# Attention values with V as the stationary operand and spread denominators, on eight cores

**Profiler page.** The page is one execution under the profiler, slowest core; times in us unless marked ns, Lnnn a source line. Parts: engine busy times, 40 slices in busy tenths (PEclk is TensorE's granted clock), DMA queues, the critical chain, the costliest instruction groups (busy, mean ns, idle before and its releaser), DMA issues.

```text
span 1021.3 us, 13881 instructions; the slowest of 8 cores (1014.7 to 1021.3 us)
## 1 busy us (share of the span) xinstructions
PE 920.0 (90%) x5568; PEld 850.8 (83%) x5568; DVE 586.6 (57%) x909; ACT 287.1 (28%) x432; POOL 387.8 (38%) x222
## 2 busy tenths in 40 slices
PE   5689999999999999999997977999999968887892
PEld 1279999999999999999997757997675868877892
DVE  2487948586685858572417588200212377777672
ACT  3142212212222212222122154210421234545541
POOL 0276525445444535444433255320110042455540
PEclk9599999999999999999998977999755678999896
DMA  8947638464463735344421215910360253776602
GB/s 251 322 150 244 186 109 225 135 214 148 154 191 111 222 120 195 111 130 80 127 63 41 65 35 120 220 42 1 129 147 25 64 177 117 228 221 204 207 1 21
DMA packets 57884, 141.73 MB, mean 139 GB/s; under 512 B 23029, under 2 KB 26885, under 8 KB 56070
## 3 DMA queue, kind: packets, MB, share of 16 engines
q1 hardware_dynamic: 57820, 140.84, 46.3%
HBM read 139.40 MB, written 8.69 MB: 145 GB/s over the span
## 4 chain that ended last, share of the span: by engine, by line
PE 70%; DVE 13%; ACT 6%; issue 5%; DMA 3%; SPq 2%; ACTq 0%; POOL 0%; DVEq 0%
PE psum L463 16%; PE psum L465 16%; PE psum L464 16%; PE psum L469 5%; ACT Whi L447 4%; PE psum L853 3%; DMA Y<-in_x_t 2%; DVE GF L1361 2%; DVE HF L554 2%; PE psum L786 2%; PE psum L470 2%; PE psum L686 2%; PE psum L821 1%; DVE JUNK L515 1%; DVE Y L527 1%
## 5 line engine op out<-in xcount | busy, mean ns | idle before, releaser
L454 POOL TENSOR_TENSOR Wlo<-RAW,Whi 128x1024 fp32r<-128x1024 f32 (+1 forms) x93 | 242.6, 2627 | 294.4 <-ACT Whi L447 294.4
L463 PE MATMUL psum<-H,Whi 128*128 128x352 f32 x784 | 254.3, 324 | 10.1 <-POOL H L580 5.8
L465 PE MATMUL psum<-H,Wlo 128*128 128x352 f32 x784 | 253.4, 323 | 0.0
L464 PE MATMUL psum<-H,Whi 128*128 128x352 f32 x784 | 253.3, 323 | 0.0
L447 ACT ACTIVATE Whi<-RAW 128x1024 fp32r<-128x1024 f32 x110 | 111.1, 1045 | 190.8 <-PE psum L465 119.8
L463 PEld LDWEIGHTS psum<-H,Whi 128*128 128x128 f32 x784 | 148.3, 189 | 12.1 <-issue 5.6
L469 PE MATMUL psum<-H,Whi 128*128 128x260 f32 x480 | 125.1, 357 | 27.7 <-DVE GU L1355 13.9
L464 PEld LDWEIGHTS psum<-H,Whi 128*128 128x128 f32 x784 | 148.3, 189 | 0.0
L465 PEld LDWEIGHTS psum<-H,Wlo 128*128 128x128 f32 x784 | 148.2, 189 | 0.0
L469 PEld LDWEIGHTS psum<-H,Whi 128*128 128x128 f32 x480 | 97.1, 202 | 31.8 <-DVE GU L1355 15.8
L463 PE MATMUL psum<-G,Whi 128*128 128x352 f32 x352 | 115.3, 328 | 8.3 <-DVE Y L659 8.3
(11 more groups left out here) (201 smaller groups left out, 1257.9 us busy)
## 6 DMA issues: line engine op xcount, KB each, us to landing
ADAT<-in_w_ada_t SPq DMA_DIRECT2D x56, 512.0 KB, 5.7
RAW<-in_ffn_wg SPq DMA_DIRECT2D x29, 512.0 KB, 4.7
RAW<-in_ffn_wu SPq DMA_DIRECT2D x29, 512.0 KB, 6.8
RAW<-in_ffn_wd SPq DMA_DIRECT2D x25, 512.0 KB, 6.0
ADA<-in_w_ada_first SPq DMA_DIRECT2D x8, 1024.0 KB, 21.1
RAWG<-in_ffn_wg SPq DMA_DIRECT2D x9, 512.0 KB, 5.0
RAWH<-in_ffn_wu SPq DMA_DIRECT2D x9, 512.0 KB, 4.7
rows_a<-lines_a SPq DMA_DIRECT2D x32, 138.8 KB, 6.0
```

The costliest lines, as they stand in the source:

```text
L454: eng.tensor_tensor(Wlo[q % RINGS][:, 0:n], RAW[raw_slot(q)][:, 0:n], Whi[q % RINGS][:, 0:n].bitcast(F32), ALU.subtract).then_inc(split_by ...
L463: pe.matmul(out, whi, xhi, start=first, stop=False)
L464: pe.matmul(out, whi, xlo, start=False, stop=False)
L465: return pe.matmul(out, wlo, xhi, start=False, stop=last)
```

**Starting point.**

- time, median of 3 runs: 1024.45 us (1023.02 to 1024.52)
- span of the profiled execution, slowest core: 1021.3 us
- spans of the 8 cores: 1014.7 to 1021.3 us
- TensorE busy: 920.0 us (90%), 5568 matmuls
- VectorE busy: 586.6 us (57%)
- ScalarE busy: 287.1 us (28%)
- TensorE's share of the chain that ended last: 70%
- chain, value products L853: 3%
- mean granted TensorE clock, median of each die: 0.916, 0.916

**Reference program.**

```python
def softmax_parts(s, sink):
    m = jnp.max(s, -1, keepdims=True)
    if sink is not None:
        m = jnp.maximum(m, sink)
    p = jnp.exp(s - m)
    den = jnp.sum(p, -1, keepdims=True)
    if sink is not None:
        den = den + jnp.exp(sink - m)
    return p, den, m
...
    p, den, m = softmax_parts(s, sink_b)
    o = jnp.einsum('nbhgqk,nbkhd->nbqhgd', p, vv.astype(jnp.float32))
    o = o / den[..., 0].transpose(0, 1, 4, 2, 3)[..., None]
...
    mixed = jnp.concatenate([oa.reshape(Bn, S, -1), ob.reshape(Bn, S, -1)], -1).astype(h.dtype)
    return mixed @ w_out, ...
```

**Change tried.** V becomes the stationary operand and the turned probabilities the moving one, so the output of a head is 64 features on partitions by 128 queries, two heads to a bank of 128 partitions. The turning of the outputs (`out_pe`) and the OUT buffers go. A denominator now belongs to a column, so its reciprocals are spread over 64 partitions by a product of the broadcast reciprocals with the identity (`rden_pe`, 8 products for each half, into bank 1), kept in SBUF by ScalarE (`rden_act`), and multiplied in by VectorE (`out_dve`). The first half does this at units 8 to 11, the second around unit 15 and after it. The first product of w_out waits for all the parts, the sample's among them.

```diff
             if u < NH:
-                out, cols, blocks = bank[4][:, HD * u:HD * u + HD], slice(HD * u, HD * u + HD), NB
+                t, s, cols, blocks = u // 2, u % 2, slice(HD * u, HD * u + HD), NB
             else:
                 s, t = (u - NH) // 4, (u - NH) % 4
-                out = bank[5][:, (2 * t + s) * HD:(2 * t + s + 1) * HD]
                 cols, blocks = slice(512 + HD * s, 512 + HD * s + HD), 3
+            out = bank[4 + u // NH][HD * s:HD * s + HD, t * P:(t + 1) * P]
             for i in range(blocks):
                 rows = slice(HD, P) if i == NB - 1 else slice(0, P)
-                last = pe.matmul(out, PT[u % 3][rows, i, :], V[rows, i, cols], start=(i == 0), stop=(i == blocks - 1))
+                last = pe.matmul(out, V[rows, i, cols], PT[u % 3][rows, i, :], start=(i == 0), stop=(i == blocks - 1))
             last.then_inc(pv_done, 1)
 
+        def rden_dve(dve, b):
+
+            dve.wait_ge(exp_done, NH * (b + 1))
+            if b == 1:
+                dve.wait_ge(sink_exp, 1)
+                out_step(dve, dve.tensor_tensor(DEN[:, NH:], DEN[:, NH:], ESINK[:, :], ALU.add))
+            dve.reciprocal(RDEN[:, NH * b:NH * b + NH], DEN[:, NH * b:NH * b + NH]).then_inc(rden_set, 1)
+
+        def rden_pe(pe, b):
+
+            pe.wait_ge(rden_set, b + 1)
+            if b == 0:
+                pe.wait_ge(s_read, NH)
+            else:
+                pe.wait_ge(rden_kept, 1)
+            for t in range(4):
+                for s in range(2):
+                    h = 2 * t + s if b == 0 else NH + 4 * s + t
+                    last = pe.matmul(bank[1][HD * s:HD * s + HD, t * P:(t + 1) * P], RDEN[:, h:h + 1].to_broadcast([P, HD]),
+                                     ident[:, :], start=True, stop=True)
+            last.then_inc(rden_spread, 1)
+
         def out_dve(dve, b):
 
             dve.wait_ge(pv_done, NH * (b + 1))
...
-        def out_pe(pe, b):
-            pe.wait_ge(out_normed, b + 1)
-            pe.wait_ge(s_read, 2 * NH)
-            for t in range(4):
-                src = OUT[b][:, 2 * t:2 * t + 2, :].rearrange("p h d -> p (h d)")
-                last = pe.transpose(bank[6 if b == 0 else 0][:, t * P:(t + 1) * P], src, ident[:, :])
-            last.then_inc(out_turned, 1)
...
+            dve.wait_ge(rden_kept, b + 1)
+            dve.tensor_tensor(MIXF[b][:, :, :], bank[4 + b].rearrange("p (t q) -> p t q", q=P), MIXF[b][:, :, :],
+                              ALU.mult).then_inc(out_normed, 1)
+
+        def rden_act(act, b):
+            act.wait_ge(rden_spread, b + 1)
+            act.activation(MIXF[b][:, :, :], bank[1].rearrange("p (t q) -> p t q", q=P), ACT.Copy).then_inc(rden_kept, 1)
...
                 if u % 2:
                     if u > 1:
                         values_pe(pe, u - 1)
+                    if u == 15:
+                        rden_pe(pe, 1)
                     values_pe(pe, u)
-            out_pe(pe, 0)
+                if u == 8:
+                    rden_pe(pe, 0)
             sample_values_pe(pe)
-            out_pe(pe, 1)
...
-                if u == 12:
+                if u == 8:
+                    rden_dve(dve, 0)
+                if u == 9:
                     out_dve(dve, 0)
+                if u == 11:
+                    mix_lo_dve(dve, 0)
                 if u == 14:
                     sample_norm_dve(dve)
+                    rden_dve(dve, 1)
...
                     if d == 0:
-                        pe.wait_ge(mix_lo, 2 if k < 4 else 3)
-                        pe.wait_ge(out_normed, 2)
+                        pe.wait_ge(mix_lo, 3)
```

More of the change, by code:

```diff
@@ L310, in build @@
         o = at["CB"]
-        OUT = [arena.at(f"OUT{i}", [P, NH, HD], F32, o + 2048 * i) for i in range(2)]; o += 4096
+        MIXF = [arena.at(f"MIXF{i}", [P, 4, P], F32, o + 2048 * i) for i in range(2)]; o += 4096
         SPA = arena.at("SPA", [NH, NSA], F32, o); o += 1568
@@ L367, in build @@
         sink_sum, sink_exp = sem("sink_sum"), sem("sink_exp")
-        out_normed, out_turned, mix_hi, mix_lo = (sem(x) for x in ("out_normed", "out_turned", "mix_hi", "mix_lo"))
+        rden_set, rden_spread, rden_kept, out_normed, mix_hi, mix_lo = (sem(x) for x in (
+            "rden_set", "rden_spread", "rden_kept", "out_normed", "mix_hi", "mix_lo"))
         samp_q, samp_pe, samp_exp = sem("samp_q"), sem("samp_pe"), sem("samp_exp")
@@ L881, in mix_parts @@
-        def mix_parts(b):
-            src = bank[6 if b == 0 else 0].rearrange("p (t q) -> p t q", q=P)
-            return src, H2[:, 4 * b:4 * b + 4, 0, 0:P], H2[:, 4 * b:4 * b + 4, 1, 0:P]
+            dve.wait_ge(rden_kept, b + 1)
[4 more added lines that the diff above has]
+            act.activation(MIXF[b][:, :, :], bank[1].rearrange("p (t q) -> p t q", q=P), ACT.Copy).then_inc(rden_kept, 1)
@@ L886, in sample_query, with mix_hi_act, mix_lo_dve @@
+        def mix_hi_act(act, b):
+            act.wait_ge(out_normed, b + 1)
+            act.activation(H2[:, 4 * b:4 * b + 4, 0, 0:P], MIXF[b][:, :, :], ACT.Copy).then_inc(mix_hi, 1)
+        def mix_lo_dve(dve, b):
+            dve.wait_ge(mix_hi, b + 1)
+            dve.tensor_tensor(H2[:, 4 * b:4 * b + 4, 1, 0:P], MIXF[b][:, :, :], H2[:, 4 * b:4 * b + 4, 0, 0:P].bitcast(F32),
+                              ALU.subtract).then_inc(mix_lo, 1)
         def sample_query(act):
@@ L1197, in _ @@
                     q += 1
+                if u == 8:
+                    rden_act(act, 0)
+                if u == 10:
+                    mix_hi_act(act, 0)
                 if u == 12:
                     sample_exp_act(act)
[L1200 to L1208, removed]
+                if u == 13:
+                    act.wait_ge(sink_sum, 1)
+                    act.activation(ESINK[:, :], ESINK[:, :], ACT.Exp).then_inc(sink_exp, 1)
+            rden_act(act, 1)
+            mix_hi_act(act, 1)
+            act.wait_ge(samp_ready, 1)
+            act.activation(H2[:, :, 0, P:], mixS[:, :, :], ACT.Copy).then_inc(mix_hi, 1)
             while q < PIECE_AT["ffn2_wg", 0] + RINGS:
@@ L1330, in _ @@
             out_dve(dve, 1)
[L1331 to L1338, removed]
+            sample_out_dve(dve)
+            mix_lo_dve(dve, 1)
+            dve.wait_ge(mix_hi, 3)
+            dve.tensor_tensor(H2[:, :, 1, P:], mixS[:, :, :], H2[:, :, 0, P:].bitcast(F32), ALU.subtract).then_inc(mix_lo, 1)
             dve.wait_ge(stored, 16 * 3)
```

**Predicted.** TensorE at clock 0.50 was taken to bound the stage. Without the clock, minus 7 plus 4.4 to 7.7 us came to no change worth naming; a clock rise, taken as 14 us, gave 1010 us, range 998 to 1027.

**After the run.** New time over old: 0.9689, so faster.

| | before | after |
|---|---|---|
| time, median | 1024.28 us (4 runs, 1023.02 to 1024.52) | 991.88 us (4 runs, 990.76 to 992.27) |
| span of the profiled execution, slowest core | 1021.3 us | 988.9 us |
| spans of the 8 cores | 1014.7 to 1021.3 us | 984.7 to 988.9 us |
| mean granted TensorE clock, by core | 0.912 to 0.923 | 0.950 to 0.956 |
| TensorE busy | 920.0 us, 5568 matmuls | 885.6 us, 5592 matmuls |

The ratio is 0.9689 (95% interval 0.9675 to 0.9704): faster by 3.1%, 32.4 us. Of the 32.4 us between the two profiled spans, 29.5 lie in the attention stage. The other 2.9 lie outside it; the two profiles are of different cores, and I don't attribute them. Some executions of a kernel fall into a slower state, with the cores of one die at a lower clock; ratios here compare the others alone, while the medians are over all runs.

A forecast was written before the change was run, and what follows sets the result against it.

The forecast's parts named there:

- the deciding cause: Attention stage: TensorE's granted clock decides, since without it the sum is no change worth naming; 14 us taken.
- Step 1: Attention stage: TensorE is busy for all of 740 to 750 us at clock 0.50, other engines have slack; the clock decides.
- Step 2: Attention stage: dense new value products lift the clock from 0.50; a rise near 745 us saves some 19 us, near 770 some 7.
- my picture: Attention stage: the clock is at 0.50, then the new value products lift it between 745 and 770 us; 14 us taken.
- the earliest rise: Attention stage: the clock rises near 745 us, saving some 19 of the 38 us left before 783.
- Step 3: Value products: a new record costs 0.21 us against 0.245 at the lower clock; 144 records save about 5 us.
- Step 4: Added spreading products: 16 products, 32 records at 0.21 us, cost 6.7 us, or 3.4 us at the higher clock.
- The wait for the reciprocals: Middle of the attention stage: TensorE waits about 1 us for the reciprocals.
- The sum without the clock: Attention stage, clock aside: minus 7 us plus 4.4 to 7.7 us, no change worth naming.
- The other side: Attention stage: clock stays 0.50, spreading products and waits cost more than values save, 1027 us; chance 0.17 slower by over 0.2%.

**Why the prediction was wrong.**

The prediction was 1010 us with a range of 998 to 1027; measured 991.88 us. The direction and the deciding cause were right, the size was not.

**The main cause.** The gain is TensorE's clock in the attention stage. Before, each value product moved 64 columns past 128 loaded ones, and the granted clock was 0.50 (1.2 GHz) from 726 us to the sample's score products at about 787, and on none of the eight cores did it stay up. With 128 columns moved it stayed at 1.00 (2.4 GHz) until 775 us, in the sample's products. Put into the kernel before alone, without the spreading products and the new division, the exchange of the operands gave 990.59 us (0.9686 of the time before); the rest of the change with the old products gave 1024.12 us (1.0008). So the shape of the products is the cause, and by itself the whole of it. And the wider move is enough without the smaller load: with 128 columns still loaded and 128 moved, half of them for nothing, the kernel took 992.24 us. Whether a smaller load alone would do was not run.

**Step 1, right: TensorE bounds the stage and its clock decides.** The stage shrank from 91.0 to 61.5 us, and of the 29.5 us only 12.6 lie in the value products (31.0 to 18.5 us of the chain). 19.4 lie in lines that do the same work as before: scores (10.0), turning of the probabilities (5.2), the sample's scores (2.0) and its values (2.2). The turning of the outputs, which is gone, gave 1.9, and the spreading products and the added waits took 2.1 and 2.2 back.

**Step 2, wrong, and the one that put the time outside the range: when the clock would be high.** The prediction let the clock fall at the start of the stage as before, and then rise somewhere between 745 and 770 us, worth 19 to 7 us, with 14 taken. It never fell. Up to the fall at 726 us the trace before shows a hole of 1.2 us and then the first value products, and the hole stayed in the changed kernel (1.15 us) without a fall. The question to ask of the rows at that point was which of the things just ahead of the fall the change removes; I took the fall as given. A run that made my picture true, with the first four heads in the old shape, took 1008.81 us: the clock fell at 727 and rose at 761 us, 4 us into the new products. So the size that I gave was that of a fall followed by a rise, and the error lies in the fall. The range, too, stood on the earliest rise, at 745 us, and left out the case of no fall. By the prediction's own arithmetic, half of what ran at the lower clock, that case was worth 28.5 us for 726 to 783 us alone, which makes some 996 us, below the range.

**Step 3, wrong: the value products save 5 us by themselves.** I priced a new record at 0.21 us against 0.245 for an old one, both at the lower clock. With the first four heads in the old shape, the first 12 records in the new shape ran at the lower clock; behind them, 12 old ones of the kernel before:

```profile
757.09 3.01 PE L857 MATMUL psum<-PT,V 128*64 128x128 f32 x12
```

```profile
730.38 3.01 PE L853 MATMUL psum<-V,PT 128*128 128x64 f32 x12
```

L857 and L853 are the value products. Both take 3.01 us to the last record's end, and 2.94 us to the start of the next work, 0.245 a record. Within a run of full blocks a record starts 0.213 us behind the one before, in both shapes; the rest is spent at the first record of a head and around its last block, which has 64 rows and not 128. My 0.21 us was such a steady rate, and I set it against an average that holds these costs. At the higher clock 12 records of two heads of B, which have no such block, took 1.50 and 1.65 us in the old shape and 1.45 to 1.49 in the new. So at one and the same clock the new shape saves next to nothing, and the 12.6 us that the value products gained are the clock's.

**Step 4, wrong in size: the spreading products at 6.7 us, or 3.4 at the higher clock.** They took 2.1 us of the chain, 1.09 us for the first 16 records, which is 0.068 us for one. At the lower clock each group took 1.9 to 2.0 us (1.98 the first, 0.124 a record), 3.9 together. I priced them one behind the other. In the trace of the changed kernel they start in pairs, 7 ns apart within a pair and 0.109 us from pair to pair, where the value records of one head start 0.109 us apart each. By the code, successive spreading products go to alternate halves of the partitions, while the blocks of one head go to the same half. The second group, whose first products go to the other half than the values of head 14, starts among them, again at half the distance (L854 is the value products, L875 the spreading products; the records overlap):

```profile
770.12 0.27 PE L854 MATMUL psum<-PT,V 128*64 128x128 f32 x1
770.18 0.27 PE L875 MATMUL psum<-ident,RDEN 128*64 128x128 f32 x1
770.23 0.27 PE L854 MATMUL psum<-PT,V 128*64 128x128 f32 x1
770.29 0.27 PE L875 MATMUL psum<-ident,RDEN 128*64 128x128 f32 x1
```

The Trainium skill, "TensorE: Matmul & The Clock Gate", Part 3 on packing small matmuls, says that products on different tiles of the array can run at once. These starts agree with it, but no run here changes the order of the halves alone. The wait for the reciprocals came as forecast: 0.51 + 0.08 + 0.12 us in the chain ahead of the first group, against about 1 us.

**The sum without the clock, right by errors that cancel.** It was given as about zero: 5 us saved by the value products and 2 by the turning of the outputs, against 4.4 to 7.7 us added. The kernel with all but the new products should then have cost 2.4 to 5.7 us more, and measured 1.0008 (0.9991 to 1.0024), from 0.9 us less to 2.5 us more. The saving of 5 us was not there, and the spreading products cost little more than half of what I gave them.

**The other side, 1027 us if the clock stayed at 0.50.** It was a real case: the kernel with the old products has that clock through the stage and takes 1024.12 us. It did not come: the turning and score products between the values, which I feared would keep the clock down, ran as before, and the clock stayed at 1.00. The clock of the kernel before rose at 787 us in the sample's scores, as the prediction read it; they are four products of 384 columns in eight records, though, and not eight products.

On the clock itself the Trainium skill, "TensorE: Matmul & The Clock Gate", Part 1, says that the throttled state is the default and that activity releases it, and its table has two states, 1.2 and 2.4 GHz. The traces agree on the two: apart from the moments of a change, each stretch shown here is granted 0.50 or 1.00. They add that the profile's busy share does not tell which: TensorE was busy for all of 728 to 756 us at 0.50 in the run with four old heads, and for all of 730 to 750 us at 1.00 in the changed kernel.

**What to carry to other kernels.**

When TensorE is fully busy at half clock, look at what its products move, and ask what shape they could have: exchanging stationary and moving operand, so that each product moves 128 columns and not 64, gave 3.1% of a 1 ms kernel, and so did merely moving 128 columns of which half were useless. Price a change of shape at both clocks, compare like with like (a steady rate with a steady rate, heads with the same blocks), and look at the rows just ahead of the fall of the clock: if the change alters one of the things there, "the clock doesn't fall" is a case of its own, and here the right one. Count the untouched lines of the stage too, for they held more of the gain than the changed one. Whether issuing the blocks of the two heads of a pair in turn, since they now go to different halves, would bring them what the spreading products show was not tried.

**What the runs showed of the hardware that was not expected.**

- Doubling the columns moved by a value product (64 to 128, 128 loaded, float32) raised the 12 records of two heads of B at the higher clock from 1.50 and 1.65 us to 1.54, 1.55 and 1.70 only, and turned a clock of 0.50 into one of 1.00 over some 50 us.
- Value products of one head of A in the old and the new shape (128 loaded and 64 moved, 64 loaded and 128 moved) took the same 2.94 us at the lower clock.
- Products that write alternate halves of the partitions took 0.068 us a record at the higher clock and 0.124 at the lower one; the same 64 loaded and 128 moved columns, with one half written many times in a row, took 0.121 to 0.124 at the higher for heads without a short block and 0.133 for those with one.
- In the profiled execution of the kernel with the rest of the change alone, two of the eight cores ended much earlier (1008.8 and 1011.2 us, the others 1020.4 to 1025.7). On them the clock rose shortly after the first spreading products, at about 778 and 780 us, and not in the sample's scores near 790. Over all its runs 18 of 80 cores ended below 1012 us, and of the kernel before, over its 13 runs beside it, 6 of 104. The slowest core sets the time, so this gave nothing. Core 0 (PE, PEld, DVE, ACT, POOL, clock, DMA share, GB/s):

```profile
775.00:776.00 1.00, 1.00 (x12) 1.00 (x12) 0.00 (x0) 0.29 (x2) 0.00 (x0) 0.50 0.06 16
...
778.00:779.00 1.00, 1.00 (x5) 0.28 (x3) 0.30 (x2) 0.00 (x0) 0.00 (x0) 0.83 0.03 8
779.00:780.00 1.00, 1.00 (x12) 1.00 (x12) 1.00 (x3) 0.51 (x1) 0.00 (x0) 1.00 0.00 0
```

Whether the other six cores missed that rise by their timing is not shown.
